# Experts in fixed group order, one tile of token slots per step, and the crowded group's experts read again at the end

### What is the reference?

```python
group_p, group_idx = lax.top_k(jax.nn.softmax(group_logits, axis=-1), 1)
...
in_group = expert_logits[jnp.arange(n_tok), group_idx]
exp_p, exp_idx = lax.top_k(jax.nn.softmax(in_group, axis=-1), TOP_K_IN_GROUP)
...
h = jax.nn.silu(jnp.einsum("td,edf->tef", t, expert_w_gate)) * jnp.einsum("td,edf->tef", t, expert_w_up)
h = h * combine[:, :, None].astype(h.dtype)
y = jnp.einsum("tef,efd->td", h, expert_w_down)
```

### What does the change do?

The groups are taken in their own order, 0 to 3, with one tile of slots for each, and 20 steps of one expert and one tile replace 16 experts of one or two tiles. The tokens of a group beyond its first 128 go to a fifth tile, which is worked on last; the weights of that group's four experts are read and split a second time for it. Only these last four readings depend on the routing. The gather ahead of the first expert makes one tile and not two; the other four tiles are gathered between the steps of the first two experts. The high halves of the first two chunks are rounded during the routing. Two small loads of norm vectors move into the vectors that are loaded together and transposed.

```diff
-        for e in range(NEXP):
+        for e in range(STEPS):
             for h in range(2):
-                ks = [(KT // 2 * h, KT // 2)] if (e, h) != (0, 0) else [(0, 2), (2, 2)]
-                chunks.append((("gu", 2 * e + h), [(what, (e, k0), (kn, W)) for k0, kn in ks for what in ("gate", "up")]))
+                chunks.append((("gu", 2 * e + h), [(what, (e, KT // 2 * h), (KT // 2, W)) for what in ("gate", "up")]))
             if e:
                 chunks.append((("ed", e - 1), [("down", (e - 1, 0), (2, D))]))
-        chunks.append((("ed", NEXP - 1), [("down", (NEXP - 1, 0), (2, D))]))
-
-        def place(largest, g):
-
-            i = (g - largest) % GROUPS
-            return i + 1 if i else 0
-
-        def tiles_of(e):
-
-            return (0, 1) if e < PER_GROUP else (e // PER_GROUP + 1,)
+        chunks.append((("ed", STEPS - 1), [("down", (STEPS - 1, 0), (2, D))]))
+
+        def tile_of(e):
+            return e // PER_GROUP
 
...
             def gate_up(e, half):
 
-                if (e, half) == (0, 0):
-                    n = part[("gu", 0)] % PARTS
-                    pe.wait_ge(S("first_high"), 1)
+                s = tile_of(e)
+                n = take_high(("gu", 2 * e + half))
+                wh, wl = (w[:, n, :].rearrange("p (u k n) -> p k u n", u=2, k=KT // 2) for w in (w_hi, w_lo))
+                xh, xl = slot_x(x_hi, xs_hi, s), slot_x(x_lo, xs_lo, s)
+                ps = PS[:, use[("gate_up", e)][0], :] if half else claim(pe, ("gate_up", e), e % 2)
+                ps = ps.rearrange("p (u n) -> p u n", u=2)
+                if e == 0:
+                    for what in ("x0h", "x0l"):
+                        read_out(pe, (what, half))
+                for k in range(KT // 2):
+                    high_products(ps, wh[:, k], tuple(t[:, KT // 2 * half + k, :] for t in (xh, xl)), True, (half, k) == (0, 0))
+                yield
+                take_low(("gu", 2 * e + half))
+                for k in range(KT // 2):
+                    ins = low_product(ps, wl[:, k], (xh[:, KT // 2 * half + k, :],), True, half == 1 and k == KT // 2 - 1)
+                if half:
+                    close(ins, ("gate_up", e), ("gu", 2 * e + 1))
                 else:
-                    n = take_high(("gu", 2 * e + half))
-                wh, wl = (w[:, n, :].rearrange("p (u k n) -> p k u n", u=2, k=KT // 2) for w in (w_hi, w_lo))
-                tiles = tiles_of(e)
-                todo = [(low, s) for low in range(2) for s in tiles] if e == 0 else [(low, s) for s in tiles for low in range(2)]
-                for low, s in todo:
-                    if low:
-                        ps = PS[:, use[("gu", e, s)][0], :]
-                        if s == tiles[0]:
-                            take_low(("gu", 2 * e + half))
-                    else:
-                        ps = PS[:, use[("gu", e, s)][0], :] if half else claim(pe, ("gu", e, s), parity(e, s) + 2 * (e == 1))
-                    ps = ps.rearrange("p (u n) -> p u n", u=2)
-                    xh, xl = slot_x(x_hi, xs_hi, s), slot_x(x_lo, xs_lo, s)
-                    for k in range(KT // 2):
-                        x = tuple(t[:, KT // 2 * half + k, :] for t in (xh, xl))
-                        if (e, s, low) == (0, 0, 0) and k % 2 == 0:
-                            for what in ("x0h", "x0l"):
-                                read_out(pe, (what, KT // 4 * half + k // 2))
-                            if (half, k) == (0, 2):
-                                take_high(("gu", 0))
-                        if low:
-                            ins = low_product(ps, wl[:, k], x, True, half == 1 and k == KT // 2 - 1)
-                        else:
-                            high_products(ps, wh[:, k], x, True, (half, k) == (0, 0))
-                    if low and half:
-                        close(ins, ("gu", e, s), ("gu", 2 * e + 1) if s == tiles[-1] else None)
-                    elif low and s == tiles[-1]:
-                        spent(ins, ("gu", 2 * e))
-                    yield
+                    spent(ins, ("gu", 2 * e))
+                yield
 
             def rest_gathered(k):
 
                 for i, (what, r) in enumerate((("xsh", r_hi), ("xsl", r_lo))):
...
-
-                    def part_of(low, half):
+                s, c = tile_of(e), slice(e % 2 * P, e % 2 * P + P)
+                read_out(pe, ("hidden_T", e))
+                for low in range(2):
+                    if low:
+                        take_low(("ed", e))
+                    for half in range(2):
+                        if not low and e % PER_GROUP == 0:
+                            claim(pe, ("y", s, half), y_bank(s, half))
...
-            kept_busy(9)
+            counted(by_tile[:, 1], trib, 1, True)
+            close(counted(everyone, onesb, 1, True), "rank")
+            kept_busy(6)
...
-            for what, r, banks in (("x0h", r_hi, (6, 7, 2, 3)), ("x0l", r_lo, (4, 5, 6, 7))):
-                if r is r_lo:
-                    pe.wait_ge(S("r_split"), TT)
-                for j in range(4):
-                    ps = claim(pe, (what, j), banks[j])
-                    for k in (2 * j, 2 * j + 1):
-                        ins = gathered(ps[:, (k - 2 * j) * T:(k - 2 * j + 1) * T], r, k, slice(0, T), k == 2 * j)
+            for j in range(2):
+                for i, (what, r) in enumerate((("x0h", r_hi), ("x0l", r_lo))):
+                    if r is r_lo:
+                        pe.wait_ge(S("r_split"), TT)
+                    ps = claim(pe, (what, j), (6, 2)[i] + j)
+                    for k in range(4):
+                        ins = gathered(ps[:, k * P:(k + 1) * P], r, 4 * j + k, slice(0, P), k == 0)
                     close(ins, (what, j))
-            for half in range(2):
-                advance(gate_up(0, half))
 
...
+            halves = [gate_up(0, 0), gate_up(0, 1)]
+            for _ in range(2):
+                for g in halves:
+                    next(g)
             pe.wait_ge(S("placed"), 2)
+            rest_gathered(0)
+            rest_gathered(1)
             for half in range(2):
-                for i, _ in enumerate(gate_up(1, half)):
-                    if (half, i) == (0, 1):
-                        combination_by_slot()
-                    rest_gathered(KT // 2 * half + i)
-                if half == 0:
-                    hidden_turned(0)
+                steps = gate_up(1, half)
+                next(steps)
+                rest_gathered(2 + 2 * half)
+                if half:
+                    combination_by_slot()
+                next(steps)
+                rest_gathered(3 + 2 * half)
+            hidden_turned(0)
+            rest_gathered(6)
+            rest_gathered(7)
             placement_turned(0)
             placement_turned(1)
             expert_down(0)
             placement_turned(2)
-            for e in range(2, NEXP):
+            for e in range(2, STEPS):
                 if e == PER_GROUP:
                     for what in ("xsh", "xsl"):
                         read_out(pe, (what, KT - 1))
...
+            low_rows(0)
             group_of(0)
...
+            rank, slot = (ps[:, o:o + TT * GROUPS].rearrange("p (t g) -> p t g", t=TT) for o in (0, TT * GROUPS))
+            after(v.scalar_tensor_tensor(sm(1), rank, float(P) + 0.5, moved_by[:].unsqueeze(1).broadcast_to([P, TT, GROUPS]), ALU.is_gt, ALU.mult))
+            after(v.tensor_tensor(sm(1), slot, sm(1), ALU.add))
             after(v.tensor_tensor(sm(1), sm(1), sm(2), ALU.mult))
             after(v.tensor_reduce(sm(4, 1), sm(1), AX.X, ALU.add))
...
-            placed(slice(0, T))
-            low_rows(0)
+            placed(slice(0, P))
             low_rows(1)
-            placed(slice(T, SLOT_TILES * P))
-            for j in range(4):
-                evacuated(v.tensor_copy(flat(x_lo[:, 2 * j:2 * j + 2]), full(ve, ("x0l", j))), ("x0l", j))
-            split_ahead(part[("gu", 0)] + 1, 0)
+            largest = e_of[:, 0]
+            evacuated(v.scalar_tensor_tensor(largest, ps[:, 4 * GROUPS:5 * GROUPS], float(P) + 0.5, counts[:, 1], ALU.is_gt, ALU.mult), "rank")
+            read_out(ve, "rank")
+            v.tensor_reduce(first[:], largest, AX.X, ALU.max).then_inc(S("first_known"), 1)
+            placed(slice(P, SLOT_TILES * P))
+            for j in range(2):
+                evacuated(v.tensor_copy(x_lo[:, 4 * j:4 * j + 4, 0:P], full(ve, ("x0l", j)).rearrange("p (k n) -> p k n", k=4)), ("x0l", j))
+
+            def rest_low(k):
+                ps = full(ve, ("xsl", k))
+                v.tensor_copy(x_lo[:, k, P:T], ps[:, 0:P])
+                evacuated(v.tensor_copy(xs_lo[:, k], ps[:, P:]), ("xsl", k))
+
+            def low_halves(name):
+                split_ahead(part[name] + 1, 0)
+
+            low_halves(("gu", 0))
+            low_halves(("gu", 1))
+            rest_low(0)
...
-            split_ahead(part[("gu", 1)] + 1, 0)
+            low_halves(("gu", 2))
+            rest_low(1)
```

(141 more changed lines are left out.)

134 lines of the change are left out of this document (46 added, 88 removed).

### What does the profiler show before the change?

How to read it: one execution, slowest core, us unless ns; L and a number is a source line. 1 busy time by engine, 2 the same in 40 slices (tenths; PEclk the granted TensorE clock), 3 DMA queues, 4 the chain that set the end, 5 groups by cost and what they waited for, 6 DMA issues and landing times.

```text
span 1175.8 us, 16601 instructions
## 1 busy us (share of the span) xinstructions
PE 1148.2 (98%) x6669; PEld 996.5 (85%) x6669; DVE 819.1 (70%) x1042; ACT 624.9 (53%) x782; POOL 154.1 (13%) x137
## 2 busy tenths in 40 slices
PE   8999999999999999999999999999999998999997
PEld 8977888888899888888889999989988777888875
DVE  7467876666964787666698943696277676468977
ACT  4464643443565554434456744774485425457763
POOL 8600220000410022000042040004110000000000
PEclk9999999999999999999999999999999999999999
DMA  9724466656365446655534332344156318569990
GB/s 273 169 86 143 145 225 204 181 189 203 116 208 179 133 153 221 210 179 185 199 116 173 119 110 73 141 146 141 36 197 215 108 43 279 182 225 333 357 335 36
DMA packets 140525, 204.74 MB, mean 174 GB/s; under 512 B 16195, under 2 KB 99858, under 8 KB 140450
## 3 DMA queue, kind: packets, MB, share of 16 engines
q1 hardware_dynamic: 138226, 195.79, 51.2%
q0 software_dynamic: 2224, 7.90, 2.1%
HBM read 202.63 MB, written 1.05 MB: 173 GB/s over the span
## 4 chain that ended last, share of the span: by engine, by line
PE 85%; DVE 8%; DMA 3%; ACT 2%; issue 2%; SPq 0%; DVEq 0%; ACTq 0%
PE PS L449 21%; PE PS L454 15%; PE PS L677 10%; PE PS L489 9%; PE PS L647 8%; DVE w_lo L1555 2%; PE PS L1335 2%; PE PS L593 2%; DMA ring<-in_expert_w_up 2%; PE PS L1348 2%; ACT w_hi L2278 1%; DVE st L1584 1%; PE PS L1260 1%; DVE res L1582 1%; PE PS L1071 1%
## 5 line engine op out<-in xcount | busy, mean ns | idle before, releaser
L1555 DVE TENSOR_TENSOR w_lo<-ring,w_hi 128x2048 fp32r<-128x2048 f32 x170 | 402.3, 2374 | 131.5 <-ACT w_hi L2278 129.9
L2278 ACT ACTIVATE w_hi<-ring 128x2048 fp32r<-128x2048 f32 x169 | 323.0, 1914 | 169.2 <-PE PS L454 108.7
L449 PE MATMUL PS<-w_hi,o_hi 128*128 128x512 f32 x340 | 133.4, 392 | 2.8 <-ACT w_hi L2278 1.7
L449 PE MATMUL PS<-w_hi,o_lo 128*128 128x512 f32 x340 | 132.9, 391 | 0.0
L2290 ACT ACTIVATE AR<-PS 128x512 f32<-128x512 f32 x100 | 55.8, 597 | 96.0 <-PE PS L1335 38.1
L489 PE MATMUL PS<-x_both,w_hi 128*128 128x512 f32 x448 | 106.1, 389 | 0.0
L489 PEld LDWEIGHTS PS<-x_both,w_hi 128*128 128x128 f32 x448 | 84.1, 188 | 17.4
L454 PE MATMUL PS<-x_both,w_lo 128*128 128x256 f32 x656 | 85.4, 283 | 0.2 <-DVE w_lo L1693 0.2
L454 PE MATMUL PS<-w_lo,o_hi 128*128 128x512 f32 x340 | 85.6, 389 | 0.0
L454 PEld LDWEIGHTS PS<-x_both,w_lo 128*128 128x128 f32 x656 | 83.4, 191 | 2.5 <-DVE w_lo L1693 0.4
L677 PE MATMUL PS<-w_hi,x_both 128*128 128x512 f32 x320 | 84.5, 399 | 0.2 <-DVE x_both L2081 0.2
(11 more groups left out here) (500 smaller groups left out, 1987.5 us busy)
## 6 DMA issues: line engine op xcount, KB each, us to landing
ring<-in_mlp_w SPq DMA_DIRECT2D x64, 1024.0 KB, 5.4
ring<-in_w_in SPq DMA_DIRECT2D x32, 1024.0 KB, 6.6
ring<-in_c_w_in SPq DMA_DIRECT2D x12, 1024.0 KB, 5.2
ring<-in_expert_w_gate SPq DMA_DIRECT2D x24, 512.0 KB, 4.8
ring<-in_expert_w_up SPq DMA_DIRECT2D x24, 512.0 KB, 6.0
ring<-in_expert_w_down SPq DMA_DIRECT2D x11, 1024.0 KB, 5.9
ring_e<-in_expert_w_down SPq DMA_DIRECT2D x5, 1024.0 KB, 6.7
ring<-in_a_w_in SPq DMA_DIRECT2D x4, 1024.0 KB, 8.2
```

What stands on the lines that cost most here:

```text
L449: mm(out, a, b, start=first and i == 0, stop=False, skip_group_check=True)
L1555: v.tensor_tensor(w_lo[:, m % PARTS], ring_at(index[split[m]]), w_hi[:, m % PARTS].bitcast(F32), ALU.subtract)\
L2278: a(w_hi[:, m % PARTS], ring_at(index[split[m]]), ACT.Copy).then_inc(S("hi_split"), 1)
```

### How long did it take before?

| | value |
|---|---|
| median of 3 runs | 1177.6 us (1176.48 to 1179.24) |
| the profiled execution, its own time | 1177.58 us |
| its span in the trace | 1175.8 us |
| TensorE matmul busy (PE) | 1148.2 us, 98% |
| TensorE weight load busy (PEld) | 996.5 us, 85% |
| VectorE busy (DVE) | 819.1 us, 70% |
| ScalarE busy (ACT) | 624.9 us, 53% |
| HBM read | 202.63 MB, 173 GB/s over the span |
| chain that ended last | PE 85%, DVE 8%, DMA 3%, ACT 2%, issue 2% |

### What was expected?

TensorE was taken to bound the expert stage. The start's gain, later gathers and VectorE's load left it 3 us behind at 998; with 1.3 us perhaps won and 1 to 2 us of transfers, about +2.5 us: 1180 us, range 1171 to 1188.

### What happened to the run time?

Change in run time: +0.93%.

The changed kernel took 1188.87 us (median, 1188.23 to 1189.78) beside 1177.48 us of the kernel before on the same chip: a ratio of 1.0093, 95% interval 1.0077 to 1.0109. It is slower by about 11 us. The profiled execution took 1188.39 us and its span is 1186.7 us, 10.9 us more than before.

What follows compares the result with a forecast made beforehand.

Steps and rivals of the forecast that it cites:

- TensorE bounds the stage, and only waits can move: Expert stage: TensorE busy 80.71 of 82 us, 8.6 us per expert and tile; same matmuls, so only waits can change.
- The start is won: Start of the expert stage: first gate and up begins at about 968 us once its tile is gathered, about 2.6 us won.
- The later gathers: Gathers of the other tiles, after the first expert's start: they take back about 1.7 us of the gain.
- VectorE has too much work in the first 30 us, and TensorE loses 7 us there: First experts, 971.6 to 998 us: splits, gather copies and routing crowd VectorE; TensorE loses 7 us, where it lost 3.1.
- Of the transfers 1 to 2 us may show: Expert weights over some 18 steps: 8.8 to 9.2 us of transfer per expert against 8.6; 1 to 2 us may show.
- The single wait before 1132 may go: Late in the expert stage: TensorE's single wait of 1.3 us before 1132 us may disappear.

### Why the prediction had the side right and the size too small

**The main cause.** The change takes 13.2 us more from the first gather to the last spread, for two reasons of which each was shown by taking it away. (A turn is the transposing of a step's hidden rows by TensorE; in the last step the spread, which takes these rows back to the tokens, stands in its place.) First, the weights that are now there early are not split early: VectorE and ScalarE run in order, and the splits of the fourth to seventh chunk stand behind steps that wait for TensorE. With these splits moved ahead of such steps, and no work removed, the turn of the third expert's hidden rows came 7.6 us earlier after the first gather, the stage was 5.1 us shorter, and the kernel took 1.0024 times the time of before and not 1.0093. A part of this loss is TensorE's clock, which fell behind the waits: with the splits left late and the longest waits filled with unused matmuls, 3.7 us were won up to that turn. Second, from 1012 us on the transfers are the bound, at 362 GB/s; with half the bytes from the fifth step on TensorE had no wait from 1012 to 1150 us and 4.1 us went. With both taken away the ratio was 0.9986 and the stage was 2.2 us longer than before. The kernel before with only the wait for the routing taken away had a stage 2.1 us shorter than before, so about 4 us of the change stay unexplained. The kernel that lacks both losses still waits 5.4 us for VectorE at the start, and what one tile to a step costs in itself was not measured alone.

**"TensorE bounds the stage, and only waits can move": held for the work, not for the clock.** Steps without a wait take 8.43 us, 0.16 less than before, and nearly all that was lost is waits and a slower clock. The prediction had no term for the clock, which was 0.90 and not 1.00 between 960 and 1012 us.

**"The start is won": held.** The first gate and up began at 966.60 us, and the estimate was 968; but the first gather itself came 2.3 us earlier in that execution, and from the gather on it took 3.9 us where the estimate allowed 3.0. Alone, with the kernel before reading its weights in fixed order, the wait taken away was worth 2.1 us of the stage and a ratio of 0.9978; the estimate was 2.6. The later gathers cost what was estimated: 32 matmuls of 512 columns, 0.227 us apart, in place of 32 of 384 columns, 0.175 us apart, are 1.7 us.

**"VectorE has too much work in the first 30 us, and TensorE loses 7 us there": the wrong reason in the main, and the size too small.** This is the step that failed. In the stretch that it named, 971.6 to 998 us, TensorE was idle for 5.5 us, so the 7 came near, but by luck: only 2.0 us of these waits stood behind a VectorE that had worked without a pause, and 3.2 us behind one that had just been idle for 2.63. The rest of the loss was not foreseen. From 998 to 1012 us TensorE was idle for 4.5 us more, in two waits for roundings of ScalarE, whose work the prediction had not counted, and the granted clock was 0.76. Over 960 to 1012 us it was idle for 10.8 us (5.5 before). VectorE was busy for 34 of these 52 us, less than before. With 4.4 us of its copies taken away the stage was 0.8 us shorter; with the same work in another order, 5.1. The price of work was counted and the place of each split in its program was not: a chunk that was asked for at 979.35 us was rounded at 1005.98, while TensorE waited for it. The Trainium skill, page "TensorE: Matmul & The Clock Gate", section "Architectural detail: the array is 16× 32×32, not 1× 128×128", says that ScalarE's and VectorE's queues are strict first in, first out. The trace agrees: VectorE stood 2.63 us in front of a step of the routing, though the high half that its next split needs had been ready since 979.7 us.

**The late slots.** The prediction did not follow a late low half on to the transfers. A slot is free again only when the low half is made, so between 944 and 970 us the transfers stood nearly still, and until 1003 us they moved 174 GB/s, half of the 362 that they reached later. With the splits moved ahead that second stretch moved 255. The rows of the changed kernel:

```profile
944.00:970.00 26.00, 25.23 (x152) 18.75 (x151) 20.54 (x48) 13.40 (x17) 0.00 (x0) 1.00 0.08 27
970.00:1003.00 33.00, 25.00 (x108) 19.39 (x107) 21.00 (x46) 14.58 (x28) 1.04 (x2) 0.93 0.54 174
```

**"Of the transfers 1 to 2 us may show": the mechanism right, the term mis-sized.** It measured 4.1 us, and 6.0 with the splits moved ahead (151.9 us from the third expert's turn to the last spread, and 145.9 with half the bytes as well). An expert's 3.146 MB take 8.69 us at the measured 362 GB/s; a step of TensorE takes 8.43, and 17 steps of 0.26 us are 4.4. The prediction had set 8.8 to 9.2 us against 8.6 over 18 steps, which is 3.6 to 10.8 us, and then let only 1 to 2 us of it show. The chain of waits of the changed kernel (start us, us, what) shows the round of one slot, with no TensorE in it. From one load to the second half of the next it takes 11.65 us, and in such a round the four slots take one chunk each:

```profile
1035.11 6.95 DMA ring_e<-in_expert_w_down
1042.08 1.93 ACT w_hi L2267
1044.03 2.30 DVE w_lo L1533
1046.35 0.37 SPq L2921
1046.76 6.78 DMA ring_e<-in_expert_w_up
```

The Trainium skill, page "DMA: Bandwidth & Descriptors", section "Where 436 GB/s comes from", states about 358 GB/s as the bound of transfers from HBM. The 362 GB/s of this stretch lie about 1% above it.

**"The single wait before 1132 may go": it did not.** It was 1.71 us and ended at 1132.42; in the changed kernel a wait of 1.78 us ended at 1143.84 instead.

**The sum.** The prediction was 2.5 us slower, 1180 us; its terms add up to 2.7 to 3.7, and 11 were measured. It had the side right, with VectorE's work as the main term, which the runs show to be the smaller part of the cause. The stage lost 13.2 us. Ahead of it 2.3 us were won in the profiled execution (first gather at 962.74 and not 964.99 us), 0.6 of it in a shorter placement (2.1 us from the last token's group to the gather, 2.7 before), and the rest earlier. That rest was not part of the prediction, and it varies between executions.

### What carries over to other kernels?

When a transfer is moved earlier, move every step that consumes it earlier too, in the program of each engine that runs in order; otherwise the buffer stays full and the transfer behind it pays. A stage that reads one weight block per tile must be compared with its transfers at the step length of an undisturbed step: 8.69 us of transfer against 8.43 us of matmul looked equal and cost 4 to 6 us over 17 steps. A gain at the start of a stage is worth less when something else bounds the rest of it: 7.6 us won at the third expert were 5.1 at the end. And when one trace shows no gain, look at the stretch that was changed: the waits filled won 3.7 us there, and a fall of the clock elsewhere in the same execution hid it in the sum.

### What did the runs show of the hardware that was not expected?

The granted clock of TensorE fell to 0.57 between 988 and 992 us and to 0.72 between 1000 and 1012 (mixtures of the levels 2.4 and 1.2 GHz), behind waits of 3.20 and of 2.27 us, and eight matmuls of 512 columns then took 2.95 us and not 1.98. Filling these waits with matmuls kept it at 1.00 in these stretches.

It also fell without a long wait. In the one trace of the kernel with filled waits it was 0.52 from 964 to 970 us, from the first gather (matmuls of 128 columns) on, though TensorE had been busy for 11.2 of the 12 us up to 964 and its longest wait in them was 0.29 us. The seven other traces show 1.00 from 964 to 970 us, and why this one fell stays open.

Far ahead of the experts, the trace of the kernel before had lost time behind a wait: between 55 and 80 us its clock was 0.93, and in the changed kernel 1.00, with a wait of 0.53 us and not 2.00 there; the 32 matmuls behind it took 3.81 us and not 5.44. These are the rows of before and, in the second fence, of the changed kernel:

```profile
55.00:80.00 25.00, 22.95 (x148) 19.57 (x148) 14.94 (x34) 15.92 (x54) 0.17 (x1) 0.93 0.47 133
```

```profile
55.00:80.00 25.00, 23.52 (x164) 20.08 (x163) 15.78 (x36) 16.96 (x56) 0.24 (x1) 1.00 0.43 123
```

Whether the two small loads that the change moved did this was not tried; the kernel with fixed order only, which keeps them where they were, also shows 1.00 there.
